# Spreading projection matmuls evenly over attention steps, and reordering the sigmoid gate, in a three-block transformer kernel

### What is the reference?

```python
proj = hn @ w_in[l]
(q_sb, k_sb, v_sb, z_ssd, x_ssd, b_ssd, c_ssd, dt_ssd, q_hg, f_hg, i_hg, g_hg) = jnp.split(proj, split_at, axis=-1)
# 4 heads; z of one block of queries and all earlier keys
log_keep = jnp.where(mask, jax.nn.log_sigmoid(-z), 0.0)
csum = jnp.cumsum(log_keep, axis=-1)
log_w = jax.nn.log_sigmoid(z) + (csum[..., -1:] - csum)
w = jnp.where(mask, jnp.exp(jnp.where(mask, log_w, 0.0)), 0.0)
# x_ssd, b_ssd, c_ssd: convolution of 4 taps, then silu; z_ssd, q_hg, g_hg: silu
xbc = jax.nn.silu(causal_depthwise_conv(jnp.concatenate([xs, bm, cm], axis=-1) * vmask, conv_w, conv_b))
```

### Which lines change?

The projection's groups are spread evenly over the 56 steps, where they had been spread in proportion to the step's width plus 256 columns. On ScalarE the first Exp of a gate moves from piece j = 2 to j = 1 of the next unit, and the last Exp from j = 0 of the unit after that to j = 2, right behind the Ln. On VectorE the low part of the next unit's weights is made ahead of the eviction of piece j = 1, and the product with the finished gate stands ahead of the first two taps at j = 0.

```diff
-    width = [sum(steps[b % NS][3] + 2 * P for b in range(c)) for c in range(N + 1)]
-    k_groups = lambda c: range(KT * rest * width[c] // width[N], KT * rest * width[c + 1] // width[N]) if 0 <= c < N else ()
+    k_groups = lambda c: range(KT * rest * c // N, KT * rest * (c + 1) // N) if 0 <= c < N else ()
...
-                if gated(u - 1) and j == 2:
+                if gated(u - 1):
                     n = n_gated(u - 1)
-                    act.wait_ge(s_cm, n + 1)
-                    nc.scalar.activation(ce[:, :], ce[:, :], ACT.Exp, scale=-1.0).then_inc(s_cx, 1)
-                    act.wait_ge(s_cx, n + 1)
-                    nc.scalar.activation(ce[:, :], ce[:, :], ACT.Ln, bias=1.0).then_inc(s_cl, 1)
-                if gated(u - 2) and j == 0:
-                    n = n_gated(u - 2)
-                    act.wait_ge(s_cl, n + 1)
-                    nc.scalar.activation(ce[:, :], ce[:, :], ACT.Exp, scale=-1.0).then_inc(s_ce, 1)
+                    if j == 1:
+                        act.wait_ge(s_cm, n + 1)
+                        nc.scalar.activation(ce[:, :], ce[:, :], ACT.Exp, scale=-1.0).then_inc(s_cx, 1)
+                    if j == 2:
+                        act.wait_ge(s_cx, n + 1)
+                        nc.scalar.activation(ce[:, :], ce[:, :], ACT.Ln, bias=1.0).then_inc(s_cl, 1)
+                        act.wait_ge(s_cl, n + 1)
+                        nc.scalar.activation(ce[:, :], ce[:, :], ACT.Exp, scale=-1.0).then_inc(s_ce, 1)
...
             def piece(p):
                 u, j = p // 3, p % 3
+                if j == 1 and u + 1 < NU:
+                    w.split_lo(dve, (u + 1) % 2, (u + 1) // 2)
...
                 evict(u, j)
-                if j == 1 and u + 1 < NU:
-                    w.split_lo(dve, (u + 1) % 2, (u + 1) // 2)
...
+                if j == 0 and gated(u - 2):
+                    finish(u - 2)
                 if is_x(u - 1):
...
-                if j == 0 and gated(u - 2):
-                    finish(u - 2)
```

### Where does the old version spend its time?

The page is one execution under the profiler, slowest core; times in us unless marked ns, Lnnn a source line. Parts: engine busy times, 40 slices in busy tenths (PEclk is TensorE's granted clock), DMA queues, the critical chain, the costliest instruction groups (busy, mean ns, idle before and its releaser), DMA issues. The chain is left out here.

```text
span 3592.3 us, 48153 instructions
## 1 busy us (share of the span) xinstructions
PE 3451.9 (96%) x17578; PEld 2819.0 (78%) x17578; DVE 2169.0 (60%) x4264; ACT 1539.1 (43%) x3062; POOL 121.8 (3%) x151
## 2 busy tenths in 40 slices
PE   8999999989999999999999799999879989999999
PEld 6878887867777777777777688788867877878887
DVE  5477774475555666667676636766666566654443
ACT  4254453344444454444444436674324322332222
POOL 0000001000000000000000200000000000000000
PEclk9999999999999999999999989999889999999999
DMA  4232225621111222222223401122313222323223
GB/s 147 90 109 96 88 89 181 197 74 59 59 54 60 62 68 68 65 65 64 64 89 108 150 30 33 51 68 85 121 71 100 97 84 78 103 88 98 96 94 123
DMA packets 162585, 316.84 MB, mean 88 GB/s; under 512 B 33744, under 2 KB 79360, under 8 KB 162224
## 3 DMA queue, kind: packets, MB, share of 16 engines
q1 hardware_dynamic: 144432, 268.49, 22.7%
q0 software_dynamic: 15808, 36.89, 3.3%
q10 hardware_dynamic: 2112, 8.39, 0.6%
HBM read 260.22 MB, written 59.71 MB: 89 GB/s over the span
## 5 line engine op out<-in xcount | busy, mean ns | idle before, releaser
L137 ACT ACTIVATE all_w_hi<-all_w_raw 128x1024 fp32r<-128x1024 f32 x241 | 253.5, 1053 | 452.9 <-PE om_z L155 261.5
L142 DVE TENSOR_TENSOR all_w_lo<-all_w_raw,all_w_hi 128x1024 fp32r<-128x1024 f32 x241 | 294.9, 1224 | 243.3 <-ACT all_w_hi L137 243.2
L155 PE MATMUL om_z<-all_hi,all_w_hi 128*128 128x512 f32 x640 | 257.3, 402 | 7.4 <-DVE all_w_lo L142 4.3
L155 PE MATMUL om_z<-all_hi,all_w_lo 128*128 128x512 f32 x640 | 255.6, 399 | 0.0
L155 PE MATMUL om_z<-all_lo,all_w_hi 128*128 128x512 f32 x640 | 253.7, 396 | 0.0
L2122 DVE CUSTOM_DVE_ANT_0 at_logit<-da_qk,at_bias 128x256 f32<-128x256 f32 (+1 forms) x384 | 130.2, 377 | 164.2 <-issue 163.5
L155 PE MATMUL pr_g<-all_hi,all_w_hi 128*128 128x344 f32 (+1 forms) x624 | 216.2, 346 | 11.0 <-PEq L45 4.9
L1668 ACT ACTIVATE at_p<-at_logit,da_pair_max 128x256 f32<-128x256 f32 (+1 forms) x384 | 177.5, 465 | 99.4 <-DVE da_pair_max L2122 99.4
L1660 ACT ACTIVATE at_pt<-da_tr 128x512 f32<-128x512 f32 (+1 forms) x192 | 101.3, 528 | 263.5 <-PE da_tr L1860 263.3
L155 PE MATMUL pr_g<-all_hi,all_w_lo 128*128 128x344 f32 (+1 forms) x624 | 204.6, 328 | 0.0
L155 PE MATMUL om_z<-om_h_hi,all_w_hi 128*128 128x512 f32 x512 | 202.3, 395 | 1.7 <-DVE all_w_lo L142 1.7
(11 more groups left out here) (827 smaller groups left out, 8913.6 us busy)
## 6 DMA issues: line engine op xcount, KB each, us to landing
all_w_raw<-in_w_mlp SPq DMA_DIRECT2D x128, 512.0 KB, 3.5
all_w_raw<-in_w_qkv SPq DMA_DIRECT2D x136, 256.0 KB, 2.7
all_w_raw<-in_w_ug SPq DMA_DIRECT2D x48, 512.0 KB, 3.9
all_w_raw<-in_w_in SPq DMA_DIRECT2D x27, 512.0 KB, 3.5
all_w_raw<-in_w_v SPq DMA_DIRECT2D x20, 512.0 KB, 4.6
vhat<-ag_vst ACTq DMA_DIRECT2D x4, 2048.0 KB, 7.4
ow_v<-vhat SPq DMA_DIRECT2D x16, 512.0 KB, 3.3
da_before<-o_groups POOLq DMA_DIRECT2D x32, 256.0 KB, 3.7
```

What stands on the lines that cost most here:

```text
L137: self.nc.scalar.activation(self.hi[b][:, :], self.raw[b][:, :], ACT.Copy).then_inc(self.hi_done[b], 1)
L142: self.nc.vector.tensor_tensor(self.lo[b][:, :], self.raw[b][:, :], self.hi[b][:, :].bitcast(F32), ALU.subtract).then_inc(self.lo_done[b], 1)
L155: last = self.nc.tensor.matmul(out, wp[b][:, w], ap[:, k, cols], start=(k == 0 and m == 0), stop=(k == KT - 1 and m == 2))
```

### How fast was the old version?

| | |
|---|---|
| time, median of 3 (lowest to highest) | 3594.07 us (3589.92 to 3602.07) |
| profiled execution: its own time / its span | 3594.07 / 3592.3 us |
| TensorE matmul busy | 3451.9 us (96%) |
| VectorE busy | 2169.0 us (60%) |
| ScalarE busy | 1539.1 us (43%) |
| mean granted clock | 0.979 |
| projection matmuls, first to last start | 2031.6 to 2570.8 us |
| sums of the attention steps, first to last start | 2107.6 to 2447.1 us |
| VectorE split of one unit's weights, mean | 1224 ns |

### Did it help?

The kernel now needs 0.81% more time.

| | before | after |
|---|---|---|
| time, median | 3595.48 us (3589.92 to 3602.07) | 3624.61 us (3618.87 to 3630.26) |
| ratio, 95% interval | | 1.0081 (1.0056 to 1.0105) |
| profiled execution: its own time / its span | 3594.07 / 3592.3 us | 3614.36 / 3612.6 us |
| projection matmuls, first to last start | 2031.7 to 2570.8: 539.1 us | 2032.1 to 2595.0: 562.9 us |
| ScalarE busy | 1539.1 us | 1537.2 us |

The kernel became 0.8% slower, 29 us by the medians. The profiled execution of the changed kernel is 10 us shorter than its median, so its stretches show rather too little than too much of the loss. In the two profiled executions, 20.3 us apart, all of it lies between the first and the last projection matmul, a stretch that is 23.8 us longer; no engine has more work.

A forecast was written before the change was run, and what follows sets the result against it. The prediction took TensorE to bound the projection stage. About 10 us of new waits against 6.9 us removed gave +3 us, so 3597 us, range 3584 to 3612.

The forecast's parts named there:

- the likeliest case: Whole kernel: time within 0.3% of before, chance 0.54, against 0.16 faster and 0.30 slower; point forecast 3597 us.
- The mechanism: Convolved units, piece j = 1: ScalarE's early Exp waits for VectorE's eviction, two taps and clamp, delaying the next attention step.
- its price: Projection stage: about 9.4 us of chain against some 8.3 us of cover; 0 to 2.8 us wait per convolved unit, about 10 us in all.
- the start of the chain: Convolved units: about 9.4 us counted from the end of the projection piece, with VectorE's eviction (0.5 us) first.
- The cover: TensorE: a wide step with its first product and the rest of the step before offers some 8.3 us on average.
- its best case: Projection stage: ScalarE's wait mostly covered, narrow steps' waits vanish with what followed in the clock; 3583 us; faster has chance 0.16.
- The credit for the even spread: Projection stage: 6.4 groups in every step let narrow steps cover most of TensorE's 6.9 us of waits for the low stick operand.
- VectorE's moves: Projection stage: earlier gating product and earlier weight split shorten VectorE's pieces by what no row shows TensorE waiting for.
- the units without convolution: Projection stage: no wait was priced for these units; the about 10 us covers the eight convolved units only.

### Why was the prediction wrong?

The measured time, 3624.61 us, lies above the range that was given (3584 to 3612), and the likeliest case had been no measurable change, 3597 us.

**The main cause.** The first Exp of the gate, moved from the third to the second piece (j = 1) of the next unit, makes the kernel slower: in each of the eight convolved units ScalarE waits about 5.5 us for VectorE's weight split, eviction, two taps and clamp, and the attention step behind it in program order starts late. With the gate alone put back, the changed kernel went from 3624.61 to 3585.78 us; with the gate early and the width-proportional spread it stayed at 3626.62 us; with the clamp ahead of the last two taps (the gate then leaves out the convolution), which shortened ScalarE's wait from 43.9 to 22.5 us in all, it took 3590.05 us. That a queue holds up ready work is in the trace: abs, exp, ln and wt (the exponential that makes the attention weights) run in one row behind the Exp that had waited 5.00 us. The Trainium skill says in "PSUM — Partial Sum Buffer", section "Engine vs sequencer instructions", that the queues of ScalarE, VectorE and GpSimd are strictly first in, first out; for ScalarE the trace agrees.

**The mechanism was named, its price was mis-sized.** The prediction followed just this chain, from the end of a projection piece over eviction, taps, clamp and Exp to the splits that the next sums of the attention need, and put it at 9.4 us. Against it stood about 8.3 us of work that TensorE still has, and a wait of 0 to 2.8 us was left for a unit, about 10 us in all. TensorE's waits for wt came to 17.4 us. The step that failed is the start of the chain: the eviction was taken to begin where the piece ends. In the changed kernel VectorE began it 0.04 to 4.0 us later, 2.0 us on average over the eight units. It was still at its part of the attention step, and in seven of the eight the low part of the next unit's weights (1.2 us) ran right before the eviction. The change itself puts that split there; the prediction counted it only in the order before the change, and took the move only for one that shortens VectorE's pieces. From the end of the piece to the splits the trace has 10.6 us on average (9.2 to 13.4), not 9.4. The cover was about right: TensorE ran out of matmuls 7.1 us after the end of the piece, and the next step's first product adds about 1 us. By these figures an estimate of 2.5 us is left for a unit, 20 us in all; the trace has 16.6 us ahead of this product and 2.0 us at the sums behind it.

That the wait stands at this first product, whose bank wt still has to read, and not at the sums, is new too, but by the trace it adds little: in one unit wt ended at 2258.9 us and the splits at 2260.7, so the sums would have held TensorE up in any case. The part of the weight split is read from the trace; no run has the early Exp with the split left behind the eviction, so how much of the loss needs both moves stays open.

**The clock was left out of the loss.** The prediction used it only for its best case. Compare the changed kernel with the one that has the gate alone put back, in their profiled executions: the attention steps took 358.0 against 328.1 us, from the first step's product to the last's. Of these 29.9 us 17.0 are idle time of TensorE; the other 12.9 are longer busy time (332.8 against 319.9 us) for the same 1788 matmuls. An estimate of the lost clock, (1 - granted) times the stretch, gives about as much: from 2115 to 2475 us of the changed kernel 0.03 x 50 + 0.09 x 190 + 0.03 x 25 = 19.4 us, and with the gate put back 0.02 x 85 + 0.02 x 190 = 5.5 us up to 2450 us. In "TensorE: Matmul & The Clock Gate", Part 1, the Trainium skill says that the clock is set by how busy the engine has been of late; this trace agrees, with 0.50 behind a wait of 3.67 us. Against the kernel before, which was not at full clock either, 16.4 us of idle and 5.7 us of busy time were added; the profiled execution is 10 us shorter than the median, so the rest of the 29 us is not in a trace.

**The credit for the even spread came in part, and by another way.** The prediction said that more filling in narrow steps would cover most of 6.9 us of waits for the low stick operand (the low part of the softplus values). With the spread alone the longest of them, at a narrow step, fell from 2.31 to 0.91 us, but four of 0.5 to 1.2 us came at steps of 512 columns, and 5.3 us were left; in the changed kernel 5.6 us were. Yet the spread alone took 9.7 us off (3594.59 to 3584.91): in the profiled run the clock was at 1.00 from 2115 to 2390 us, where the kernel before had 0.94 and 0.97, and that is 0.06 x 85 + 0.03 x 190 = 10.8 us. The first of the two terms is seen in every trace: from 2115 to 2200 us the three kernels with the old spread had 0.94, the five with the even one 0.98 to 1.00. The second is not: with the gate put back that stretch had 0.98. Which waits brought the clock down in the kernel before is not settled by these runs. And the credit was void in the change: with the gate early, the time was the same with either spread (3624.61 and 3626.62 us).

**VectorE's moves** were said to shorten nothing that TensorE waits for. Alone they took the kernel from 3594.59 to 3590.78 us, 0.12% (0.03 to 0.21%): small, but not nothing.

**That the units without convolution do little harm** was implied, as only the eight convolved ones were priced. With the early Exp in the others alone the kernel took 3591.07 us, 0.9996 of before (0.9982 to 1.0010), although ScalarE waited 17.0 us for their clamps. That is 5 us above the 3585.78 us with the whole gate put back, so they cost a little.

### What carries over to other kernels?

Moving an instruction forward on an in-order engine moves its wait forward too: price it by what stands behind it in that queue. Count the wait from when the engine that it waits for can get to the work, with all that stands ahead there in program order, and not from when the data are ready. Where the bounding engine idles for some microseconds at a time, add the clock that it may lose behind a gap. Time the parts of a bundled change apart: here two parts gained about 10 and 4 us alone (8.5 together), and the third cost 39.

### What did the hardware show beside?

Executions of one kernel differ in length along with their mean granted clock: the changed kernel took 3614.36 us at 0.978, 3618.87 at 0.977, 3622.37 and 3626.86 at 0.975 and 3630.26 at 0.973. And a wait is not always followed by the lower clock, nor does its length alone decide: in the changed kernel the clock went to 0.50 for a time behind six of the eight waits in convolved units, that of 3.67 us and the shortest, of 1.41 us, among them, but kept 1.00 behind those of 1.61 and 1.85 us. Behind the last of these, at 2282 us:

```profile
2284.30:2290.00 5.70, 5.70 (x35) 5.15 (x36) 2.89 (x5) 4.71 (x7) 0.00 (x0) 1.00 0.01 3
```
